# Scaling the finished attention heads by their reciprocal sums on VectorE instead of GpSimd

### Which function is being tuned?

```python
xn = rms_norm(h, g_mix_norm[l])
proj = xn @ w_in[l]
q, k, v, u = jnp.split(proj, [ATTN_WIDTH, 2 * ATTN_WIDTH, 3 * ATTN_WIDTH], axis=-1)
attn = moba_attention(q, k, v)          # softmax over chosen blocks: sum(p * v) / sum(p)
conv = conformer_conv(u, b_glu[l], w_dw[l], b_dw[l], g_conv_ln[l], b_conv_ln[l])
h = h + jnp.concatenate([attn, conv], axis=-1) @ w_out[l]
hn = rms_norm(h, g_mlp_norm[l])
h = h + jnp.square(jax.nn.relu(hn @ w_mlp_in[l])) @ w_mlp_out[l]
return rms_norm(h, g_final)
```

### What was edited?

The seven "fin" items of `m` = 0 to 6 are carried out by VectorE, at the same slots; the operands and the operation stay. The semaphore `p_fin`, which GpSimd raised, goes, and its four waits are on `v_fin`, which then counts all 32 heads.

```diff
             def outproj(i):
                 if i % 4 == 0:
-                    pe.wait_ge(p_fin.h, min(8 * (i // 4 + 1), 28))
-                if i == 12:
-                    pe.wait_ge(v_fin.h, 4)
+                    pe.wait_ge(v_fin.h, 8 * (i // 4 + 1))
...
+                elif kind == "fin":
+                    m = item[1]
+                    dve.wait_ge(d_bc.h, 32 * (m + 1))
+                    dve.wait_ge(v_un.h, 4 * m + 4)
+                    if m == 0:
+                        dve.wait_ge(a_wc.h, 20)
+                        dve.wait_ge(v_wc.h, 20)
+                    for n in range(4 * m, 4 * m + 4):
+                        c, h = divmod(n, NH)
+                        r0 = 64 * (h % 2)
+                        v_fin.on(dve.tensor_tensor(out=MX[r0:r0 + 64, h // 2, 512 * c:512 * (c + 1)], in0=un[r0:r0 + 64, un_slot(n), :],
+                                                   in1=rbc[r0:r0 + 64, (n % 4) // 2, :], op=ALU.mult))
...
                 if n >= 8:
-                    dve.wait_ge(p_fin.h, n - 7)
+                    dve.wait_ge(v_fin.h, n - 7)
...
-                elif kind == "fin":
-                    m = item[1]
-                    own_done(p_fin)
-                    pool.wait_ge(d_bc.h, 32 * (m + 1))
-                    pool.wait_ge(v_un.h, 4 * m + 4)
-                    if m == 0:
-                        pool.wait_ge(a_wc.h, 20)
-                        pool.wait_ge(v_wc.h, 20)
-                    for n in range(4 * m, 4 * m + 4):
-                        c, h = divmod(n, NH)
-                        r0 = 64 * (h % 2)
-                        p_fin.on(pool.tensor_tensor(out=MX[r0:r0 + 64, h // 2, 512 * c:512 * (c + 1)], in0=un[r0:r0 + 64, un_slot(n), :],
-                                                    in1=rbc[r0:r0 + 64, (n % 4) // 2, :], op=ALU.mult))
...
                 if m >= 1:
-                    sp.wait_ge(p_fin.h, 4 * m)
+                    sp.wait_ge(v_fin.h, 4 * m)
...
-            sp.wait_ge(v_fin.h, 4)
+            sp.wait_ge(v_fin.h, 32)
             d_gf.on(sp.dma_start(out=gfin, in_=gfin_d), 16)
```

More of the change, by code:

```diff
@@ L271, in build_program @@
         d_ka = [sem("d_ka%d" % i) for i in range(2)]
-        t_qk, a_exp, t_pv, v_un, v_rec, p_fin = sem("t_qk"), sem("a_exp"), sem("t_pv"), sem("v_un"), sem("v_rec"), sem("p_fin")
+        t_qk, a_exp, t_pv, v_un, v_rec = sem("t_qk"), sem("a_exp"), sem("t_pv"), sem("v_un"), sem("v_rec")
         v_fin = sem("v_fin")
```

### What did one profiled run look like?

How to read it: one execution, slowest core, us unless ns; L and a number is a source line. 1 busy time by engine, 2 the same in 40 slices (tenths; PEclk the granted TensorE clock), 3 DMA queues, 4 the chain that set the end, 5 groups by cost and what they waited for, 6 DMA issues and landing times.

```text
span 1111.0 us, 17862 instructions; the slowest of 8 cores (1104.1 to 1111.0 us)
## 1 busy us (share of the span) xinstructions
PE 1036.3 (93%) x5490; PEld 501.3 (45%) x5490; DVE 619.3 (56%) x969; ACT 534.2 (48%) x709; POOL 156.8 (14%) x193
## 2 busy tenths in 40 slices
PE   4977999999899999899889999999999999999995
PEld 2443545454444454575334444444444444444442
DVE  2665456325431335686953646565656565656587
ACT  5533456566766668567894652222222222222243
POOL 1111033002300201654431210000000000000023
PEclk9997999999999999999899999999999999999999
DMA  8986344224412213433384222222222222222024
GB/s 281 298 231 183 96 132 130 93 69 133 128 34 54 62 48 101 138 91 96 97 278 157 95 77 65 89 68 84 73 80 77 75 79 74 84 69 76 1 118 186
DMA packets 58090, 122.23 MB, mean 110 GB/s; under 512 B 7152, under 2 KB 24176, under 8 KB 57456
## 3 DMA queue, kind: packets, MB, share of 16 engines
q1 hardware_dynamic: 57712, 121.05, 34.9%
q10 hardware_dynamic: 288, 0.06, 0.0%
HBM read 103.65 MB, written 17.37 MB: 109 GB/s over the span
## 4 chain that ended last, share of the span: by engine, by line
PE 78%; DVE 6%; issue 5%; ACT 4%; DMA 3%; SPq 2%; POOL 1%; DVEq 0%; ACTq 0%; POOLq 0%
PE ps_JB L749 19%; PE ps_SA L768 18%; PE ps_JB L644 9%; PE ps_SA L583 9%; PE ps_OB L606 7%; PE ps_SA L725 4%; PE ps_JB L639 3%; ACT sb_BIG L858 2%; PE ps_JB L606 2%; DMA sb_BIG<-x_loc 1%; DVE sb_BIG L1287 1%; PE ps_TB L617 1%; PE ps_JB L681 1%; PE ps_JB L682 1%; DMA sb_BIG<-wtap 1%
## 5 line engine op out<-in xcount | busy, mean ns | idle before, releaser
L858 ACT ACTIVATE sb_BIG<-ps_SA 128x1024 bf16<-128x1024 f32 (+1 forms) x288 | 278.7, 998 | 93.3 <-PE ps_SA L583 67.5
L768 PE MATMUL ps_SA<-sb_BIG 128*128 128x512 bf16 x1024 | 227.6, 379 | 3.6 <-DVE sb_BIG L1287 1.8
L749 PE MATMUL ps_JB<-sb_BIG 128*128 128x512 bf16 x1024 | 227.0, 379 | 0.9 <-ACT sb_BIG L901 0.9
L901 ACT ACTIVATE sb_BIG<-ps_JB 128x512 f32<-128x512 f32 x128 | 76.1, 596 | 299.3 <-PE ps_JB L749 298.2
L583 PE MATMUL ps_SA<-sb_BIG 80*128 80x512 bf16 (+3 forms) x640 | 177.2, 358 | 24.1 <-ACT sb_BIG L858 12.3
L1287 DVE TENSOR_TENSOR sb_BIG<-ps_SA,sb_BIG 128x1024 f32<-128x1024 f32 x128 | 156.7, 1224 | 53.3 <-PE ps_SA L768 53.1
L768 PEld LDWEIGHTS ps_SA<-sb_BIG 128*128 128x128 bf16 x1024 | 96.7, 98 | 129.0 <-issue 23.4
L749 PEld LDWEIGHTS ps_JB<-sb_BIG 128*128 128x128 bf16 x1024 | 100.0, 98 | 121.6 <-issue 1.8
L1237 DVE TENSOR_TENSOR sb_BIG<-sb_BIG 128x512 bf16<-128x512 f32 x128 | 88.4, 692 | 116.6 <-ACT sb_BIG L901 116.5
L606 PE MATMUL ps_OB<-sb_BIG 128*128 128x512 bf16 (+3 forms) x512 | 133.4, 351 | 8.4 <-DVE sb_BIG L1191 8.1
L644 PE MATMUL ps_JB<-sb_BIG 128*128 128x512 bf16 x544 | 136.4, 385 | 0.0
(11 more groups left out here) (135 smaller groups left out, 963.2 us busy)
## 6 DMA issues: line engine op xcount, KB each, us to landing
sb_BIG<-w_m SPq DMA_DIRECT2D x32, 1024.0 KB, 5.2
sb_BIG<-x_loc SPq DMA_DIRECT2D x48, 512.0 KB, 5.6
sb_BIG<-w_in SPq DMA_DIRECT2D x10, 1024.0 KB, 14.1
y<-sb_BIG SPq DMA_DIRECT2D x15, 512.0 KB, 2.7
sb_BIG<-r_scratch SPq DMA_DIRECT2D x16, 256.0 KB, 4.2
sb_BIG<-k_scratch SPq DMA_DIRECT2D x8, 512.0 KB, 4.7
sb_BIG<-wtap SPq DMA_DIRECT2D x8, 512.0 KB, 6.0
sb_BIG<-w_out SPq DMA_DIRECT2D x8, 512.0 KB, 5.4
```

The source lines that it names most:

```text
L749: ins = pe.matmul(JB[ft % 2][:], lhsT=W1B[fb % 2][:, k, ft * 128:(ft + 1) * 128], rhs=HN[:, k, 512 * tc:512 * (tc + 1)], start=(k == 0), s ...
L768: ins = pe.matmul(SA[ti % 2][:, half * 512:(half + 1) * 512], lhsT=FF[:, ii % 2, ft, 128 * ti:128 * (ti + 1)], rhs=W2B[:, fb % 2, ft, half ...
L858: a_exp.on(act.activation(out=PTb[:, wi % 3, 0:w], in_=SA[wi % 2][:, 0:w], func=AF.Exp, scale=0.125))
L901: a_rl.on(act.activation(out=rl[:, ft % 2, :], in_=JB[ft % 2][:], func=AF.Relu))
```

### How long did it take before?

| | before |
|---|---|
| time, median of 3 runs | 1112.67 us (1111.48 to 1113.56) |
| profiled execution: its own time, span of the slowest core | 1112.53 us, 1111.0 us |
| TensorE busy | 1036.3 us, 93% |
| VectorE busy | 619.3 us, 56% |
| ScalarE busy | 534.2 us, 48% |
| GpSimd busy | 156.8 us, 14% |
| chain that ended last, by engine | PE 78%, DVE 6%, issue 5%, ACT 4%, DMA 3%, SPq 2%, POOL 1% |

### What was expected?

TensorE was taken to bound the stretch from 105 to 590 us. Three early bursts cost +1 us in all, with perhaps 0.5 us back from GpSimd's earlier reciprocal roots: 1113.2 us, range 1109.5 to 1117.5.

### What happened to the run time?

New time over old: 1.0078, so slower.

The changed kernel is slower: 1121.96 us median against 1112.2 us, ratio 1.0078 with a 95% interval of 1.005 to 1.0105, so about 8.7 us. The spans of all eight cores grew, their mean from 1106.9 to 1115.5 us.

What follows compares the result with a forecast made beforehand.

Steps and rivals of the forecast that it cites:

- Step that failed first: Last burst, in the layer norm chain: slack before the output projection, so no cost was charged.
- Second step: Burst near 453 us, like those of 299 and 370 us: meets idle VectorE time, so no cost was charged.
- Third step: Bursts near 159, 188 and 251 us, ahead of transposes' copies and bank evacuations TensorE needs: 0.3 to 0.5 us each.
- GpSimd is not on the path, so its 40.6 us are worth nothing: The 28 multiplications taken off GpSimd, 40.6 us, were said to gain nothing by themselves.
- The work: 28 multiplications put on VectorE at 685 ns each: 19.2 us, in seven bursts of 2.7 us.
- its return: VectorE operations no longer stretched by overlapping GpSimd bursts: an estimated 1 us a burst back, VectorE gaining about 12 us net.
- the bursts near 299 and 370 us: Said to meet idle VectorE time; the one at 370.20 falls into a 9.15 us gap and costs nothing.
- The strongest other way that was named: VectorE stands still for the spread transfer; bursts delay evacuations 2.7 us in four stages, 11 us less slack: 1119 us.

### Why was the prediction wrong?

The forecast was 1113.2 us (1109.5 to 1117.5), no clear change; measured were 1121.96 us.

**The main cause.** A burst is the four multiplications of one m; the 32 heads are run in 288 units (scores, exponential, product with the values). The change puts two of the seven bursts at places in VectorE's order where TensorE has no slack for them: at the start of the convolution (m = 5, +3.1 us, mean of the cores) and in the layer norm (m = 6, +2.1 us, and 0.9 us by a side effect); a third, m = 1, costs 1.6 us. Together they make 7.7 of the 8.6 us by which the cores' mean span grew. With the same work on VectorE, but those two bursts moved into gaps further on, the kernel took 1114.88 us (ratio 1.0018, 1.0008 to 1.0029, against 1.0078); with those two back on GpSimd 1114.45 us (1.0014, 0.9999 to 1.0029). So the amount of VectorE's work is not what costs.

**Step that failed first: "the last falls into the layer norm chain, which has slack before the output projection".** It took the burst of m = 6 to cost nothing. The chain has slack to its end, but not in its middle. In core 0's timeline before (line 1102 is a scaling in the layer norm, 840 the tanh of the convolution's swish, 858 the exponential, 583 the scores' matmul):

```profile
533.99 1.99 DVE L1102 TENSOR_SCALAR sb_BIG<-sb_BIG,sb_halves 128x2048 f32<-128x2048 f32 x1
...
536.07 1.06 ACT L840 ACTIVATE sb_BIG<-sb_BIG 128x1024 f32<-128x1024 f32 x1 [1.80 <-DVE sb_BIG L1102]
...
538.19 0.59 PE L583 MATMUL ps_SA<-sb_BIG 80*128 80x512 bf16 x2 [2.75 <-ACT sb_BIG L858]
```

and after (the same four are lines 1112, 838, 856 and 583):

```profile
534.97 2.83 DVE L1029 TENSOR_TENSOR sb_BIG<-sb_BIG 64x512 bf16<-64x512 f32 x4
537.83 2.31 DVE L1109 STREAM_TRANSPOSE sb_BIG<-sb_BIG 128x2048 f32<-128x2048 f32 x1
...
540.64 1.33 DVE L1112 TENSOR_SCALAR sb_BIG<-sb_BIG,sb_halves 128x2048 f32<-128x2048 f32 x1
...
542.07 1.06 ACT L838 ACTIVATE sb_BIG<-sb_BIG 128x1024 f32<-128x1024 f32 x1 [4.53 <-DVE sb_BIG L1112]
...
544.18 1.01 PE L583 MATMUL ps_SA<-sb_BIG 80*128 80x512 bf16 x2 [5.48 <-ACT sb_BIG L856]
```

VectorE's scaled block is input to a tanh on ScalarE, and the exponentials of attention stand behind that tanh in ScalarE's order. Before the change ScalarE already stood still 1.80 us there, and TensorE 2.75 us behind it; after it 4.53 and 5.48 us. A burst of 2.83 us went into TensorE's wait as 2.73 us; on the mean of the cores the stretch grew by 2.1 us. The prediction counted TensorE's waits on VectorE only, and this one carries ScalarE's name. It belongs to the largest group of TensorE's waits before the change (slowest core, 105 to 600 us: total us, times, longest), which was left out of the sum:

```profile
PE ps_SA L583 <- ACT sb_BIG L858: 11.8, 14, 2.7
```

**Second step: the burst near 453 us (m = 5) was said to meet idle VectorE time.** VectorE did idle there before, but the idle time lay between pieces of work that it did early enough for TensorE. Now it must first wait for the spread transfer (that of the reciprocals), then multiply, and only then do what TensorE needs. Core 1 after the change, where it was worst:

```profile
454.96 3.56 DVE L1029 TENSOR_TENSOR sb_BIG<-sb_BIG 64x512 bf16<-64x512 f32 x4 [5.16 <-DMA sb_BIG<-r_scratch]
458.56 0.69 DVE L1201 COPY sb_BIG<-ps_OB 128x512 f32<-128x512 f32 x1
459.28 0.69 DVE L1063 TENSOR_TENSOR sb_BIG<-ps_JB,sb_BIG 128x512 f32<-128x512 f32 x1
...
460.12 0.27 PE L681 MATMUL ps_JB<-sb_BIG 128*128 128x64 bf16 x1 [5.84 <-DVE sb_BIG L1063]
```

Behind the burst stand the copy of a finished head and the evacuation of the convolution bank that TensorE wants next: it waits 5.84 us. Neither part costs by itself. With VectorE only waiting for the transfer, and GpSimd working, the kernel took as long as before (ratio 1.0001, 0.9983 to 1.0019), and this stretch (units 176 to 198 of the 288) was 0.3 us shorter; with four multiplications there that wait for nothing it was 0.7 us shorter than before. Only the two in a row pass the slack. Since the landing of the transfer varies, so does the price: these units took 31.4 us on the core where it landed first (11.8 us behind the start of unit 176) and 38.9 us where it landed last (17.0 us), against 30.2 to 35.8 us before.

TensorE's waits are not the whole of these 3.1 us: its idle time grew by 2.2 us, and the rest goes with its clock. On six of the eight cores the granted clock fell to 0.50 (1.2 GHz) around the wait; before the change it did so on one. Where it fell, these units took 0.7 to 2.0 us more than the shortest time of before (30.2 us) and the idle time make together; on the two cores where it stayed at 1.00, 0.2 and 0.3 us more. After the change, core 1 ahead of its wait of 5.84 us and behind it (window and length in us, busy us of each engine, granted clock, DMA share, GB/s):

```profile
440.00:454.00 14.00, 13.08 (x83) 7.73 (x82) 7.22 (x9) 10.27 (x11) 7.26 (x2) 1.00 0.59 164
460.00:465.00 5.00, 4.88 (x24) 2.93 (x25) 3.32 (x5) 1.02 (x1) 0.00 (x0) 0.50 0.18 44
```

**Third step: the early bursts** were charged 0.3 to 0.5 us each, 1 us in all. Behind m = 0 and m = 2 no cost shows (the 0.3 us of units 16 to 28 are a wait for a load of keys that ended before the burst), m = 1 cost 1.6 us. At m = 0 GpSimd's burst had itself made TensorE wait for scaled rows, on every core; core 0 before:

```profile
164.49 0.61 PE L617 MATMUL ps_TB<-sb_ident,sb_BIG 128*128 128x128 bf16 x8 [1.28 <-DVE sb_BIG L945]
```

After the change that wait is 0.23 us, and one like it stands behind m = 1, where there was none. In core 0 after, the burst of m = 1 pushes a copy of transposed rows, and the next rows' scaling comes late for TensorE:

```profile
188.12 2.83 DVE L1029 TENSOR_TENSOR sb_BIG<-sb_BIG 64x512 bf16<-64x512 f32 x4
190.97 0.69 DVE L950 COPY sb_BIG<-ps_TB 128x1024 bf16<-128x1024 bf16 x1
191.70 0.75 DVE L943 TENSOR_SCALAR sb_BIG<-sb_BIG,sb_st 128x1024 bf16<-128x1024 f32 x1
...
192.70 0.61 PE L617 MATMUL ps_TB<-sb_ident,sb_BIG 128*128 128x128 bf16 x8 [1.29 <-DVE sb_BIG L943]
```

With a second wait of 0.50 us some 11 us later (for an exponential) that is the price, the same on all eight cores; the sum of the waits for scaled rows (2.2 us before, 2.4 after) hides it.

**A freed engine moved something else.** "GpSimd is not on the path, so its 40.6 us are worth nothing" held for the gain, but GpSimd's order closes up: its casts of output weights, which stood behind the last burst (at 537 us), now start at 525.74 us, beside four small copies of VectorE on the layer norm's path. Core 0 before, then after:

```profile
523.19 0.70 DVE L1079 COPY sb_BIG<-sb_BIG 32x16 f32<-32x16 f32 x4 [0.58 <-POOL sb_BIG L1363]
...
537.37 2.78 POOL L1369 CAST sb_BIG<-sb_BIG 128x1024 bf16<-128x1024 f32 x1 [0.26 <-POOL sb_BIG L1342]
```

```profile
525.57 1.58 DVE L1089 COPY sb_BIG<-sb_BIG 32x16 f32<-32x16 f32 x4 [0.58 <-POOL sb_BIG L1360]
525.74 1.03 POOL L1366 CAST sb_BIG<-sb_BIG 128x1024 bf16<-128x1024 f32 x1 [0.27 <-POOL sb_BIG L1360]
...
527.30 0.41 PE L696 MATMUL ps_JB<-sb_BIG 128*128 128x64 f32 x2 [1.02 <-DVE sb_BIG L1089]
```

The copies take 0.88 us longer and TensorE waits 1.02 us. On all eight cores this stretch is 0.9 us longer; with the last two bursts back on GpSimd it is as long as before, and with them on VectorE at a later place it is still 0.8 us longer, so it belongs to GpSimd's missing burst and not to VectorE's new one.

**What held.** The work (19.2 us forecast, 19.9 measured), its return where VectorE no longer shares with GpSimd (the row scaling at 162 us, 1.76 to 0.73 us), and the bursts near 299 and 370 us, which cost nothing. The strongest other way that was named, VectorE standing still for the transfer and each burst then delaying evacuations by its whole 2.7 us in four stages, gave 1119 us, near the time measured, but that is partly luck: VectorE stood still at three of the seven places (m = 2, 4 and 5), 3.8 us or more on every core at the first two, and only at m = 5 did it cost anything; m = 1 and m = 6 cost without it.

**Smaller terms.** The extra 0.5 us at the end of attention (units 256 to 287) are the clock again: TensorE's idle time there is 4.9 us in both kernels, and the cores took 34.1 us where the granted clock stayed at 1.00 and up to 36.8 us where it fell to 0.50 on the way, before the change as after it. Open are the 0.6 us behind attention, the 0.4 us in units 0 to 16 and what delays the load of keys near m = 0.

### What carries over to other kernels?

Where several engines go through one ordered list, the price of moving an operation is read at each of its places: follow what stands behind it in the new engine's order to the next thing that the limiting engine waits for, through a third engine too (here VectorE to ScalarE's tanh to the exponential to TensorE). A gap on the old engine's timeline is no gap on the new one if the operation brings a wait with it: add landing time and work, and compare the sum with the slack. Compare waits place by place, since equal sums can hide one that went and one that came. And look at what closes up on the engine that was freed.

### What did the runs show of the hardware?

VectorE and GpSimd held each other up nearly in full. GpSimd's four multiplications took 5.27 us with VectorE all but idle, VectorE's four 2.83 us with GpSimd idle, 8.1 us together; begun 1.7 us apart in a kernel in which VectorE made four such multiplications beside GpSimd's own, both were done 8.5 us after the first had begun (531.88 to 540.38 us, GpSimd 7.95 us, VectorE 6.78 us). Of this the Trainium skill says on its page "SBUF — State Buffer", section "Who interferes with whom", that the two engines share a pair of ports, and that a VectorE instruction with two SBUF inputs contends with a GpSimd instruction that reads SBUF; the traces agree, with 6.78 us in place of 2.83 us.
